# A two-layer decoder step: where the second layer's scale and shift are folded and when its conditioning blocks load

### What does this kernel compute?

```python
mod = (silu(c) @ w_mod[l] + b_mod[l])[:, None, :]
sh1, sc1, g1, sh2, sc2, g2 = split(mod, 6)
y, st = mixer(x * (1 + sc1) + sh1)
x = layer_norm(ALPHA * x + g1 * y, ln1_g[l], ln1_b[l])
f = grouped_moe(x * (1 + sc2) + sh2, ...)          # top 2 of 16 experts
x = layer_norm(ALPHA * x + g2 * f, ln2_g[l], ln2_b[l])
```

### What was edited?

The scale and shift of the second layer's mixer (blocks 0 to 3) are folded with the norm's gain and bias on nine rows during the router of the first expert layer, and stored to `mod_d` folded. The exit's scale and shift go to the vector buffers `BC[:, 1]` and `BC[:, 2]` and are loaded, with the prompt gate, ahead of the last pair of experts. The norm's own vectors are loaded behind the exit. The weight loads of blocks 8 to 11 and of the first projection wait for the first tile's gathered rows (`yg_in0`). The products of the blocks move one step back in ScalarE's order, the last two on TensorE go between the transposes, in bank 2 in place of bank 1.

```diff
+        LN_ROWS = view(2 * D, 2 * D, r=DEC + 1)
+        LN_TMP = view(4 * D, D, r=DEC + 1)
+        FOLDED = KD + 1 + 4 + 1
...
                     sp.wait_ge(S("lo_rdy"), (first + last) * len(UNITS) + (len(UNITS) + UNIT0))
+                    sp.wait_ge(S("yg_in0"), 32)
                     for key in seg1.keys[:HEAD]:
                         load(key)
...
+                    if m == 2 and t < 2:
+                        next_mods(1, NEXT[2] - 1 + t)
...
-            next_mods(1, *range(NEXT[1], NEXT[2] + 1))
+            next_mods(1, *range(NEXT[1], NEXT[2] - 1))
+            modulated(2)
             pe.wait_ge(S("mod_ev"), NEXT_AT + NEXT[2])
-            modulated(2)
...
-                    act.dma_start(SCALE_SHIFT[i], mod_d[l, DEC:DEC + 1, at:at + D].to_broadcast([P, D]))\
+                    act.dma_start(BC[:, 1 + i, :] if m == 2 else SCALE_SHIFT[i], mod_d[l, DEC:DEC + 1, at:at + D].to_broadcast([P, D]))\
...
+                    if g == 0 and k == NEXT[1]:
+                        act.wait_ge(S("dve_step"), FOLDED)
+                        for n in range(4):
+                            next_store(n)
...
             next_mods(0, 0)
+            for i, w in enumerate(("ln2_g", "ln2_b")):
+                act.dma_start(LN_ROWS[:, i * D:(i + 1) * D], A[w][0:1, :].to_broadcast([DEC + 1, D])).then_inc(S("gn_in"), 16)
...
+                if l == 0:
+                    act.wait_ge(S("x_rdy"), TILES * m)
+                    prompt_gate(m)
+                    scale_shift(m + 1)
                 pair(first + last, True)
-                if l == 0:
-                    gate_norm(m)
...
                     next_bias(1)
-                    act.wait_ge(S("y_st1"), (first + last) * 16 + 32)
-                    scale_shift(m + 1)
-                    next_mods(1, NEXT[1], NEXT[1] + 1)
...
-                    if l == 0 and s < 3:
-                        next_mods(1, NEXT[1] + 2 + s)
+                    if l == 0 and s == 1:
+                        next_mods(1, NEXT[1], NEXT[1] + 1)
+                    if l == 0 and 2 <= s <= 4:
+                        next_mods(1, NEXT[1] + s)
...
+            act.wait_ge(S("hn"), 3 * TILES)
+            norm_vectors(1)
...
+            def fold_next():
+                dve.wait_ge(S("mod_ev"), NEXT_AT + 4)
+                dve.wait_ge(S("gn_in"), 64)
+                at = 16 * TOK
+                sh, sc_ = (view(at + i * D, D, r=DEC + 1) for i in range(2))
+                TT(LN_TMP, sc_, LN_ROWS[:, D:2 * D], ALU.mult)
+                dve.drain()
+                TT(sh, sh, LN_TMP, ALU.add)
+                TT(sc_, sc_, LN_ROWS[:, 0:D], ALU.mult).then_inc(S("dve_step"), 1)
+                dve.drain()
...
                 TT(mb[:, :, :], EQ, va, ALU.mult).then_inc(S("rank_step"), 1)
+                if l == 0:
+                    fold_next()
                 dve.wait_ge(S("rank_step"), 2 * l + 2)
...
-                    fold(m, FOLD)
+                    dve.wait_ge(S("bc_in"), 64 * (m + 1))
```

More of the change, by code:

```diff
@@ L793, in next_mods @@
                 for k in steps:
-                    banks = (bank[3], bank[5]) if g == 0 else (bank[1], bank[3])
+                    banks = (bank[3], bank[5]) if g == 0 else (bank[2], bank[3])
                     if k == 0:
@@ L1480, in gate_norm, with prompt_gate @@
             def gate_norm(m):
+                prompt_gate(m)
+                norm_vectors(m)
+            def prompt_gate(m):
                 l, half = divmod(m, 2)
@@ L1487, in gate_norm, with norm_vectors @@
                 act.dma_start(BC[:, 0, :], mod_d[l, DEC:DEC + 1, at:at + D].to_broadcast([P, D])).then_inc(S("ep_in"), 16)
+            def norm_vectors(m):
+                l, half = divmod(m, 2)
                 for i, w in ((1, ("ln1_g", "ln2_g")[half]), (2, ("ln1_b", "ln2_b")[half])):
@@ L1739, in next_mods @@
                             act.activation(NEXT_ST[n], banks[n % 2][0:DEC + 1, :], ACT.Copy).then_inc(S("mod_ev"), 1)
-                    if k > NEXT[g] + 1:
+                    if k > NEXT[g] + 1 and k - 2 >= 4:
                         next_store(k - 2)
@@ L2167, in modulate @@
                 R = rows(t)
-                sc_, sh = (SC[:, 0, :], SC[:, 1, :]) if t == NT else SCALE_SHIFT
+                sc_, sh = (SC[:, 0, :], SC[:, 1, :]) if t == NT else (BC[:, 1, :], BC[:, 2, :]) if m == 2 else SCALE_SHIFT
                 TT(HN[t][0:R, :], X[0:R, t, :], sc_[0:R, :], ALU.mult)
@@ L2744, in experts @@
                 pair(first + last, True)
-                dve.wait_ge(S("ep_in"), 64 * m + 64)
+                dve.wait_ge(S("ep_in"), 64 * m + (64 if l else 32))
                 def combine(t):
@@ L2961, in _ @@
             dve.wait_ge(S("x_in"), 64 + 16 * 2)
+            dve.wait_ge(S("ep_in"), 64 * 2)
             restore(1)
```

### What did one profiled run look like?

The page is one execution under the profiler, slowest core; times in us unless marked ns, Lnnn a source line. Parts: engine busy times, 40 slices in busy tenths (PEclk is TensorE's granted clock), DMA queues, the critical chain, the costliest instruction groups (busy, mean ns, idle before and its releaser), DMA issues.

```text
span 1925.3 us, 22576 instructions
## 1 busy us (share of the span) xinstructions
PE 1616.9 (84%) x7597; PEld 1138.6 (59%) x7597; DVE 1244.7 (65%) x1837; ACT 873.0 (45%) x1032; POOL 100.9 (5%) x149
## 2 busy tenths in 40 slices
PE   5899999899989984999998469989789639999980
PEld 2555456664667543878776056655456538787760
DVE  2442663426544547988986653378867679888868
ACT  1232433234331234888774322332462428788741
POOL 0001100001000002000000200000000020000011
PEclk8999999999999976999999558999799669999995
DMA  8667852228333669999998621212503379999963
GB/s 312 258 226 283 314 204 98 66 88 297 118 110 103 225 210 355 367 391 394 392 391 306 245 89 47 66 45 52 164 28 101 109 264 384 391 394 392 391 228 122
DMA packets 199839, 434.11 MB, mean 225 GB/s; under 512 B 15904, under 2 KB 20016, under 8 KB 198725
## 3 DMA queue, kind: packets, MB, share of 16 engines
q1 hardware_dynamic: 174338, 339.04, 49.3%
q0 software_dynamic: 18384, 73.10, 9.9%
q10 hardware_dynamic: 7036, 20.93, 3.1%
HBM read 378.84 MB, written 66.78 MB: 231 GB/s over the span
## 4 chain that ended last, share of the span: by engine, by line
PE 56%; DMA 14%; DVE 14%; ACT 5%; DVEq 5%; issue 5%; POOL 1%; ACTq 0%; SPq 0%; POOLq 0%
PE bank L713 23%; PE bank L1183 15%; DMA RING<-in_w_gate 4%; PE bank L697 4%; DMA RING<-in_w_up 3%; ACT WH L1781 2%; DVE WL L2678 2%; PE bank L735 2%; PE bank L764 2%; DMA RING<-in_w_mod 1%; PE bank L1108 1%; DMA RING<-in_w_in_ret 1%; PE bank L704 1%; DVE RINGR L2180 1%; PE bank L1104 1%
## 5 line engine op out<-in xcount | busy, mean ns | idle before, releaser
L2678 DVE TENSOR_TENSOR WL<-RING,WH 128x2048 fp32r<-128x2048 f32 x192 | 435.9, 2289 | 64.6 <-ACT WH L1781 63.5
L713 PE MATMUL bank<-RINGR,HTH 128*128 128x512 f32 (+3 forms) x1264 | 411.6, 409 | 9.1 <-DVE RINGR L2180 9.1
L1781 ACT ACTIVATE WH<-RING 128x2048 fp32r<-128x2048 f32 x192 | 364.9, 1916 | 119.5 <-PE bank L1183 98.0
L713 PEld LDWEIGHTS bank<-RINGR,HTH 128*128 128x128 f32 (+1 forms) x1264 | 232.4, 193 | 101.4 <-issue 35.2
L713 PE MATMUL bank<-RINGR,HTL 128*128 128x512 f32 (+3 forms) x632 | 253.8, 402 | 0.0
L2180 DVE TENSOR_TENSOR RINGR<-RING,RINGR 128x2048 fp32r<-128x2048 f32 (+1 forms) x48 | 106.1, 2211 | 191.7 <-PE bank L735 139.2
L697 PE MATMUL bank<-cst,M 128*128 128x128 f32 (+2 forms) x699 | 111.9, 290 | 136.3 <-DMA M<-h_d 54.0
L1183 PE MATMUL bank<-WH,HGH 128*128 128x512 f32 x512 | 204.7, 400 | 4.6 <-DVE HGL L2687 4.6
L1183 PE MATMUL bank<-WH,HGL 128*128 128x512 f32 x512 | 201.5, 394 | 0.0
L1183 PE MATMUL bank<-WL,HGH 128*128 128x512 f32 x512 | 201.3, 393 | 0.0
L697 PEld LDWEIGHTS bank<-cst,M 128*128 128x128 f32 (+2 forms) x699 | 88.9, 155 | 183.6 <-DMA M<-h_d 55.0
(11 more groups left out here) (339 smaller groups left out, 2172.6 us busy)
## 6 DMA issues: line engine op xcount, KB each, us to landing
RING<-in_w_gate SPq DMA_DIRECT2D x64, 1024.0 KB, 11.4
RING<-in_w_up SPq DMA_DIRECT2D x64, 1024.0 KB, 11.9
RING<-in_w_down SPq DMA_DIRECT2D x64, 1024.0 KB, 11.6
RING<-in_w_mod SPq DMA_DIRECT2D x48, 1024.0 KB, 10.8
RING<-in_w_in_ret SPq DMA_DIRECT2D x24, 1024.0 KB, 5.3
RING<-in_state_ret SPq DMA_DIRECT2D x16, 1024.0 KB, 7.3
out_ret_sample<-RING POOLq DMA_DIRECT2D x16, 1024.0 KB, 6.7
h_d<-y_d POOLq DMA_DIRECT2D x8, 1536.0 KB, 8.0
```

Of the source, the lines that this page charges most:

```text
L713: last = pe.matmul(out, x_[:, c, :], w_[:, c, :], start=start and c == n == 0, stop=stop and c == 3 and n == 2)
L1781: act.activation(WH[:, u % SPLIT, :, :], raw(u % RAW), ACT.Copy).then_inc(S("hi_rdy"), 1)
L2678: TT(WL[:, u % SPLIT, :, :], raw(u % RAW), WH[:, u % SPLIT, :, :].bitcast(F32), ALU.subtract)\
```

### How fast was the old version?

| what | value |
|---|---|
| median of three runs | 1922.77 us (1921.18 to 1926.27) |
| the profiled execution's own time | 1927.05 us |
| its span | 1925.3 us |
| granted TensorE clock, mean | 0.907 |
| TensorE / VectorE / ScalarE busy | 84% / 65% / 45% |
| moved by DMA | 434.11 MB, mean 225 GB/s |

### What was expected?

The exit's chain of waits was taken as the bound, its small transfers queuing against eight conditioning blocks. First modulate 8 us earlier, less about 1 us for issues and sums, gave 7 us faster: 1916 us, range 1908 to 1922.5.

### Faster or slower?

New time over old: 1.0048, so close to no change.

| | before | after |
|---|---|---|
| median of six runs | 1923.2 us (1921.18 to 1926.27) | 1930.87 us (1928.83 to 1933.25) |
| ratio to before, 95% interval | | 1.0048 (1.0034 to 1.0061) |
| the profiled execution's own time | 1927.05 us | 1931.55 us |
| its span | 1925.3 us | 1929.8 us |
| granted TensorE clock, mean | 0.907 | 0.911 |

The kernel became 7.7 us slower by the medians, 9.2 us by the ratio. The spans differ by 4.5 us only: the profiled execution of before, at 1927.05 us, lies 3.9 us above its median, and it reached its first modulated tile, the input of the first expert layer, 4.07 us later (667.65 against 663.58). Ahead of that point the change adds two small loads and takes nothing away. The stages that it touches are therefore compared by their own lengths.

A forecast was written before the change was run, and what follows sets the result against it.

The forecast's parts named there:

- The early part: Exit of the first expert layer: store about 4 to 5 us, first combine near 1062, 17 us earlier; router fold free.
- The first modulate: At the exit: products, eviction and normalisation bring it to about 1089 against 1096.86, 8 us earlier.
- a transfer of 22 us from 1060: At the exit: six half blocks, 6.3 MB, plus some 2.5 MB of gathers at 390 GB/s, done about 1084.
- From there VectorE's pace per tile is as before.: At the exit, behind the first modulate: VectorE's time per tile unchanged, so the 8 us gained there stays.
- about 1 us for five more issues in the last pair: Deduction of about 1 us for ScalarE's five issues in the last pair and the last two block sums between transposes.
- The stated way to the other side: At the exit: late blocks and gathers slow each other, third block near 1095, gain vanishes, about 1925 us; slower chance 0.12.

### Why was the prediction wrong?

Forecast was 1916 us, 7 us faster; measured was a ratio of 1.0048, some 9 us slower. The main cause is at the exit: from the first tile's modulate to the last tile's the kernel took 38.54 us in place of 29.03, because the last two blocks' work stands among the first tiles' transposes. That is 9.5 us, more than the 4.9 won between the last pair's end and the first modulate. Another 4.95 us went in the last pair of experts.

- **The early part was right.** With the blocks held back, the last store took 2.90 us in place of 8.90, and the first combine started at 1061.34, forecast near 1062. The fold in the router cost nothing: its three operations ran while VectorE waited for TensorE, and 1.32 us of that wait were left over.
- **The first modulate was about right, in one of two executions.** Forecast 8 us earlier, near 1089; measured 1091.69 against 1096.86, 5.2 us earlier. In a second execution of the same kernel it came 48.70 us behind the last pair's end, no earlier than in the kernel before (48.35), because the blocks landed later. The forecast reached it by a transfer of 22 us from 1060, which ends at 1082 and not at its 1084; TensorE began the third block's product at 1084.94 without a wait for a load. What it did not name is that the third tile's gating stands on ScalarE behind the product of the second block: VectorE waited 13.40 us for that gating, the scaling of the gathered rows ahead of the combine. With the blocks loaded at once, or with the products moved behind the gating, this wait fell to 0.73 and 3.92 us, and the exit from 97.52 to 92.02 and 89.81 us.
- **The step that failed at the exit: "From there VectorE's pace per tile is as before."** From the first modulate to the second it took 19.89 us in place of 12.16, and from the second to the third 11.07 in place of 9.29; the later steps were as before. In the first, TensorE did the fourth block's product right behind the first transposes, and ScalarE came to evict these only behind that product, the third block's sum and a normalisation, at 1103.62, though they were done by 1096.22. VectorE waited 10.85 us for ScalarE's half of a weight split that stands behind that eviction, and 3.11 in the kernel before. In the second, the last block's sum stood ahead of a normalisation. By the last modulate the 5.2 us won had become 4.3 us lost (1130.23 against 1125.89). The prediction had these sums between the transposes in a term of about 1 us. No run took this loss away: in every changed kernel the stretch was 36.4 to 41.0 us. Its cause is read from the trace and not shown by an experiment; with the products moved on ScalarE the loss stays, since TensorE then does the first transposes behind the third block's late product.
- **The term that was mis-sized: about 1 us for five more issues in the last pair, together with those sums.** The pair took 37.63 us in place of 32.68, and the issues were not the reason: with the same issues writing 4 KB in place of 512 KB each it took 32.68 us. The three broadcasts were put beside the last weight units where the DMA share was 1.02 to 1.05, and the units landed after 16.6 us in place of 12.0. Issued 23 us later in the same pair, they cost the pair nothing.
- **The stated way to the other side named the wrong limit.** It had the third block land near 1095 for want of bandwidth. That block was there by 1084.94; the place of the blocks' work in the order of TensorE and ScalarE was the cost.

With the broadcasts issued late in the pair and the blocks' products moved behind the rows, the ratio was 0.9982 (0.9965 to 1.0000). That kernel won 15.3 us ahead of the first modulate and still lost 12.0 behind it. Loads moved behind the last pair instead gave 1.0071, since the store then took 8.52 us. Left open: moving only the loads late shortened the pair by 5 us in the traces of two chips, but the timed ratios, 1.0052 and 1.0050, stayed within the interval of the changed kernel's 1.0048 and 1.0061. So the pair's cost is shown in the traces, and in the total only together with the other order.

### What carries over to other kernels?

When a load is held back to free a stage, list every engine that has an instruction waiting for it, and look what stands behind that instruction in the engine's order: here VectorE waited 13.40 us for a gating behind such an instruction, 3.92 once it was moved, and transposes that were done stood over 7 us. Move such instructions behind the work that the freed stage will bring, or load in time. Before loads are moved ahead into a stage, read that stage's DMA share in fine slices: here the same three broadcasts cost the pair about 5 us where the share was 1.05, and nothing 23 us later, where it was near 0.00 without them. A first result that comes 18 us earlier says nothing of the last one: follow each engine's order through to the end of the stage.

### What did the runs show that was not expected?

The expert stage, whose DMA is full for some 250 us (a share of 1.04 from 770 to 1025), leaves a window with almost no DMA in its last pair, because no next pair's weights follow. By stretch, of the kernel before:

```profile
1025.00:1030.00 5.00, 5.00 (x24) 4.14 (x23) 4.99 (x3) 3.42 (x2) 0.00 (x0) 1.00 1.05 392
1030.00:1035.00 5.00, 5.00 (x26) 4.14 (x25) 4.22 (x3) 3.90 (x5) 0.00 (x0) 1.00 0.57 208
1035.00:1040.00 5.00, 5.00 (x26) 4.13 (x25) 4.71 (x5) 3.25 (x2) 0.00 (x0) 1.00 0.00 1
```

The last three columns are granted clock, DMA share and GB/s: the share goes from 1.05 to 0.00 in 10 us while TensorE is busy throughout. In the changed kernel the late units left a gap on TensorE, and a lower clock behind it:

```profile
1030.00:1035.00 5.00, 1.96 (x10) 1.30 (x8) 4.58 (x4) 4.69 (x4) 0.00 (x0) 1.00 0.44 164
1035.00:1040.00 5.00, 5.00 (x17) 4.00 (x18) 4.85 (x3) 1.91 (x1) 0.00 (x0) 0.66 0.00 0
```

TensorE was idle for 3.04 of 5 us, and in the next 5 us its granted clock was 0.66 on average, between its two levels of 1.2 and 2.4 GHz, where it was 1.00 before the change. The 512 KB broadcasts also weighed on a 512 KB store: 2.90 us alone, 8.52 beside three of them.
